# Half-length transforms and GpSimd work in the neighbourhood heads of a two-block transformer kernel

### What is the reference?

```python
def long_conv(u, k, skip):
    L = u.shape[1]
    U = jnp.fft.rfft(u32, n=2 * L, axis=1)
    K = jnp.fft.rfft(k, axis=0)
    y = jnp.fft.irfft(U * K[None], n=2 * L, axis=1)[:, :L]
    return (y + u32 * skip.astype(jnp.float32)).astype(u.dtype)

def hyena_mixer(z, short_w, short_b, f_w1, f_b1, f_w2, f_b2, f_w3, f_freq, skip):
    ...                                   # z = h @ w_in, 3 x 512 channels
    z = zp[:, :-2] * short_w[0] + zp[:, 1:-1] * short_w[1] + zp[:, 2:] * short_w[2] + short_b
    v, x1, x2 = jnp.split(z, 3, axis=-1)
    filt = hyena_filters(L, f_w1, f_b1, f_w2, f_b2, f_w3, f_freq)
    y = x1 * long_conv(v, filt[:, 0], skip[0])
    y = x2 * long_conv(y, filt[:, 1], skip[1])
    return y

hy = hyena_mixer(z[..., :3 * C_HYENA], ...)
na = neighborhood_attention(q, k, v, k_ctx, v_ctx, rpb)      # 16 heads of 32
x = x + gt1 * (jnp.concatenate([hy, na], axis=-1) @ w_mix_out[i])
```

### Which lines change?

It splits tokens into even and odd ones. One transform of 128 frequencies is taken of each, and the 256 frequencies are the sum and the difference of the two, so the table `y_dft` has one tile of frequencies where it had two. ScalarE copies the odd half from PSUM (`conv_keep`, and `spectrum_kept` for the filters), VectorE forms sum and difference in `conv_spectrum`, and GpSimd does so for the filters (`mix_filters`) and, on the way back, for the products (`mix_sides`). A `w_in` feature block is multiplied in two halves, in different heads where `Z_FIRST` and `Z_HEAD` differ. GpSimd makes the low parts of six weight blocks in the loop (`split_low`) where VectorE made them. The loads of `mix_out` are issued at later heads, and the last forward, back and output turns stand at other heads.

```diff
-Z_BANK = (5, 6, 7, 5, 7, 7)
-TOKEN_BANK = (7, 7, 5, 7)
-FORWARD_BANK = (5, 6, 5, 6)
-BACK_BANK = (5, 6, 5, 5)
-Z_HEAD = (0, 1, 3, 6, 8, 10)
-TOKEN_HEAD = (1, 2, 7, 9)
-FORWARD_HEAD = (2, 5, 9, 12)
-BACK_HEAD = (4, 7, 11, 13)
+Z_BANK = (5, 7, 7, 5, 7, 7)
+TOKEN_BANK = (6, 5, 6, 5)
+BACK_BANK = (7, 7, 7, 5)
+Z_FIRST = (0, 1, 3, 6, 9, 12)
+Z_HEAD = (0, 2, 4, 7, 10, 13)
+TOKEN_HEAD = (1, 3, 6, 9)
+FORWARD_HEAD = (2, 4, 8, 10)
+BACK_HEAD = (5, 8, 11, 14)
...
-                elif h in (5, 7, 10, 12):
-                    load("mix_out", (5, 7, 10, 12).index(h))
+                elif h in (7, 9, 12, 15):
+                    load("mix_out", (7, 9, 12, 15).index(h))
...
+            def mix_filters(o):
+
+                pool.wait_ge(hy_act, 14 + 4 * o)
+                nc.gpsimd.tensor_tensor(y_k[:, o, :, 1, :], y_k[:, o, :, 0, :], y_odd[o], ALU.subtract)
+                nc.gpsimd.tensor_tensor(y_k[:, o, :, 0, :], y_k[:, o, :, 0, :], y_odd[o], ALU.add
+                                        ).then_inc(filters_mixed, 1)
+
+            def mix_sides(s):
+
+                pool.wait_ge(conv_y, s + 1)
+                nc.gpsimd.tensor_tensor(z_sd[:, :, 0, :], z_y[:, :, 0, :], z_y[:, :, 1, :], ALU.add)
+                nc.gpsimd.tensor_tensor(z_sd[:, :, 1, :], z_y[:, :, 0, :], z_y[:, :, 1, :], ALU.subtract
+                                        ).then_inc(sides_mixed, 1)
+
+            def split_low(n):
+
+                b = FIRST_BLOCK["w_in"] + n + AHEAD
+                for h in range(2):
+                    m = 2 * b + h
+                    pool.wait_ge(split_ready, m)
+                    pool.wait_ge(hi_ready, m + 1)
+                    nc.gpsimd.tensor_tensor(w_lo[:, m % SPLIT, :], raw(SLOT_OF[b])[:, h * HALF:(h + 1) * HALF],
+                                            w_hi[:, m % SPLIT, :].bitcast(F32), ALU.subtract).then_inc(split_ready, 1)
...
             for h in range(NH):
                 if h + 1 < NH:
                     nat_bias(h + 1)
                 nat_masked(h)
+                if h < 2:
+                    mix_filters(h)
+                if h - 3 in FORWARD_HEAD:
+                    mix_sides(FORWARD_HEAD.index(h - 3))
+                if h - 3 in Z_HEAD:
+                    split_low(6 + Z_HEAD.index(h - 3))
+            split_low(11)
...
             def filter_spectrum(i):
 
                 o, part, f = i // 4, i % 4 // 2, i % 2
-                for t in range(TT):
-                    src = y_h[:, t, 2 * o + 1, :] if part else y_sum[:, o, t, :]
-                    last = mm(ps[:, SPECTRUM_BANK[i], :], y_dft[:, part, t, f * P:(f + 1) * P], src,
-                              start=t == 0, stop=t == TT - 1)
-                last.then_inc(hy_pe, 1)
+                src = y_h[:, f, 2 * o + 1, :] if part else y_sum[:, o, f, :]
+                mm(ps[:, SPECTRUM_BANK[i], :], y_dft[:, part, f, :], src, start=True, stop=True).then_inc(hy_pe, 1)
...
             def conv_forward(s):
...
                 for part in range(2):
-                    for f in range(2):
-                        for t in range(TT):
-                            last = mm(ps[:, FORWARD_BANK[s] + part, f * T:(f + 1) * T],
-                                      y_dft[:, part, t, f * P:(f + 1) * P], z_u[:, t, :], start=t == 0, stop=t == TT - 1)
+                    for t in range(TT):
+                        last = mm(ps[:, 5 + part, t * T:(t + 1) * T], y_dft[:, part, t, :], z_u[:, t, :],
+                                  start=True, stop=True)
                 last.then_inc(conv_f, 1)
 
             def conv_back(s):
 
-                pe.wait_ge(conv_y, s + 1)
...
+                pe.wait_ge(sides_mixed, s + 1)
...
                 for c in range(2):
-                    for part in range(2):
-                        for f in range(2):
-                            last = mm(ps[:, BACK_BANK[s], c * T:(c + 1) * T], z_y[:, part, f, c * P:(c + 1) * P],
-                                      y_dft[:, 2 + part, f, :], start=part == 0 and f == 0, stop=part == 1 and f == 1)
+                    for t in range(TT):
+                        for part in range(2):
+                            last = mm(ps[:, BACK_BANK[s], c * T + t * P:c * T + (t + 1) * P],
+                                      z_sd[:, part, t, c * P:(c + 1) * P], y_dft[:, 2 + part, t, :],
+                                      start=part == 0, stop=part == 1)
                 last.then_inc(conv_t, 1)
...
+                if h in Z_FIRST:
+                    z_half(Z_FIRST.index(h), 0)
+                if h in FORWARD_HEAD:
+                    conv_forward(FORWARD_HEAD.index(h))
+                if h in BACK_HEAD:
+                    conv_back(BACK_HEAD.index(h))
                 if h in Z_HEAD:
-                    z_block(Z_HEAD.index(h))
-                elif h in FORWARD_HEAD:
-                    conv_forward(FORWARD_HEAD.index(h))
-                elif h in BACK_HEAD:
-                    conv_back(BACK_HEAD.index(h))
+                    z_half(Z_HEAD.index(h), 1)
...
+            def conv_keep(s):
+
+                act.wait_ge(conv_f, s + 1)
...
+                nc.scalar.activation(z_eo[:, 0, :, :], ps[:, 5:7, T:2 * T], ACT.Copy).then_inc(conv_kept, 1)
...
             def conv_spectrum(s):
 
                 o, half = s // 2, s % 2
-                dve.wait_ge(conv_f, s + 1)
+                dve.wait_ge(filters_mixed, o + 1)
+                dve.wait_ge(conv_kept, s + 1)
+                if s:
+                    dve.wait_ge(conv_t, s)
+                V.tensor_tensor(z_sd[:, :, 0, :], ps[:, 5:7, 0:T], z_eo[:, 0, :, :], ALU.add)
+                V.tensor_tensor(z_sd[:, :, 1, :], ps[:, 5:7, 0:T], z_eo[:, 0, :, :], ALU.subtract
+                                ).then_inc(waves_mixed, 1)
+                dve.wait_ge(waves_mixed, s + 1)
...
-                if h - 1 in Z_HEAD:
-                    ahead("w_in", 6 + Z_HEAD.index(h - 1))
                 if h in Z_HEAD:
                     z_sides(Z_HEAD.index(h))
...
+            dve.wait_ge(split_ready, 2 * (FIRST_BLOCK["mix_out"] + AHEAD))
             ahead("mix_out", 0)
```

More of the change, by code:

```diff
@@ L285, in build @@
         y_k = carve(0, 2, 2, 2, HC)
-        y_dft = carve(4096, 4, 2, T)
+        y_dft = carve(4096, 4, 2, P)
+        z_eo = carve(5120, 2, 2, T)
         y_win = carve(3072, TT, HC)
@@ L290, in build @@
         y_sum = carve(14336, 2, TT, HC)
+        z_sd = work[:, :, 512:1024].rearrange("p t (f c) -> p t f c", f=2)
+        y_odd = (carve(5120, 2, HC), work[:, :, 512:1024])
         f_norm = sb("f_norm", [P, 3, 8])
@@ L463, in build @@
         conv_f, conv_y, conv_t, conv_out = sem("conv_f"), sem("conv_y"), sem("conv_t"), sem("conv_out")
+        conv_kept, waves_mixed, sides_mixed, filters_mixed = (sem("conv_kept"), sem("waves_mixed"), sem("sides_mixed"),
+                                                              sem("filters_mixed"))
         routed, route_exp = sem("routed"), sem("route_exp")
@@ L1320, in _, with z_half @@
                          for t in range(TT)]
[L1322 to L1334, removed]
+            def z_half(i, f):
+                if f == 0:
+                    if i < 2:
+                        pe.wait_ge(proj_saved.sem, proj_saved.after("w_in", 7 + 2 * i))
+                    elif i == 2:
+                        pe.wait_ge(proj_saved.sem, proj_saved.after("w_in", 11))
+                    elif i == 3:
+                        pe.wait_ge(waves_mixed, 2)
+                    else:
+                        pe.wait_ge(conv_out, 2 * i - 4)
+                w = cut_block("w_in", 6 + i)
+                for k in range(KD):
+                    last = mm3(ps[:, Z_BANK[i], f * T:(f + 1) * T], column_tile(w, k, slice(f * P, (f + 1) * P)), x_all(k),
+                               k == 0, k == KD - 1)
+                if f:
+                    last.then_inc(split_free, 2)
             def conv_turn(s):
                 half = s % 2
[L1339 to L1342, removed]
+                if s < 2:
+                    pe.wait_ge(proj_saved.sem, proj_saved.after("w_in", 10 + s))
+                else:
                     pe.wait_ge(conv_out, 2 * (s - 1))
+                if s:
+                    pe.wait_ge(waves_mixed, s)
                 for t in range(TT):
@@ L1346, in conv_turn @@
                         last = nc.tensor.transpose(ps[:, TOKEN_BANK[s], t * T + c * P:t * T + (c + 1) * P],
-                                                   z[:, 2 * half + c, t * P:(t + 1) * P], ident)
+                                                   z[:, 2 * half + c, t:T:2], ident)
                 last.then_inc(transposed.sem, 1)
@@ L1352, in conv_forward @@
                 pe.wait_ge(tok_saved, s + 1)
[L1353 to L1357, removed]
+                if s == 0:
+                    pe.wait_ge(proj_saved.sem, proj_saved.after("w_in", 10))
+                elif s == 2:
+                    pe.wait_ge(proj_saved.sem, proj_saved.after("w_in", 13))
+                else:
```

(79 more changed lines are left out.)

### Where does the old version spend its time?

The page is one execution under the profiler, slowest core; times in us unless marked ns, Lnnn a source line. Parts: engine busy times, 40 slices in busy tenths (PEclk is TensorE's granted clock), DMA queues, the critical chain, the costliest instruction groups (busy, mean ns, idle before and its releaser), DMA issues.

```text
span 2448.3 us, 35271 instructions
## 1 busy us (share of the span) xinstructions
PE 2398.7 (98%) x12646; PEld 2025.8 (83%) x12646; DVE 1919.3 (78%) x2284; ACT 1480.9 (60%) x1808; POOL 108.7 (4%) x157
## 2 busy tenths in 40 slices
PE   8999999999989999999999999999999999999998
PEld 8787889999977788887788878888888888888886
DVE  6667876555578687487897489999999999999998
ACT  4455443555554444465544368787878787878786
POOL 0000000000010001131110000000000000000000
PEclk9999999999999999999999999999999999999999
DMA  6446765656567653585896269898989899999995
GB/s 257 162 178 222 257 242 182 192 167 165 162 148 278 258 206 101 121 126 167 309 375 240 91 251 372 340 367 339 369 343 365 343 365 347 362 350 358 355 354 231
DMA packets 101809, 637.63 MB, mean 260 GB/s; under 512 B 12282, under 2 KB 13749, under 8 KB 33680
## 3 DMA queue, kind: packets, MB, share of 16 engines
q1 hardware_dynamic: 81216, 561.26, 61.0%
q0 software_dynamic: 20496, 75.01, 12.2%
HBM read 630.65 MB, written 1.14 MB: 258 GB/s over the span
## 4 chain that ended last, share of the span: by engine, by line
PE 90%; DVE 6%; ACT 2%; issue 1%; DMA 0%; DVEq 0%; SPq 0%; ACTq 0%
PE ps L730 27%; PE ps L732 26%; PE ps L731 26%; PE ps L880 1%; DVE w_lo L2250 1%; PE ps L967 1%; PE ps L1109 1%; ACT w_hi L1655 1%; PE ps L1251 1%; PE ps L754 1%; PE ps L1136 1%; PE ps L1120 1%; PE ps L1494 1%; ACT hid L2055 1%; DVE h_lo L2964 1%
## 5 line engine op out<-in xcount | busy, mean ns | idle before, releaser
L2250 DVE TENSOR_TENSOR w_lo<-raw,w_hi 128x1024 fp32r<-128x1024 f32 x721 | 877.0, 1231 | 408.0 <-ACT w_hi L1655 381.7
L1655 ACT ACTIVATE w_hi<-raw 128x1024 fp32r<-128x1024 f32 x721 | 755.6, 1059 | 622.9 <-PE ps L732 616.3
L730 PE MATMUL ps<-w_hi,x_hi 128*128 128x512 f32 (+1 forms) x1936 | 742.3, 383 | 8.5 <-DVE x_lo L2267 4.0
L732 PE MATMUL ps<-w_hi,x_lo 128*128 128x512 f32 (+1 forms) x1936 | 725.8, 375 | 0.0
L731 PE MATMUL ps<-w_lo,x_hi 128*128 128x512 f32 (+1 forms) x1936 | 724.9, 374 | 0.0
L730 PEld LDWEIGHTS ps<-w_hi,x_hi 128*128 128x128 f32 x1936 | 365.3, 189 | 91.8 <-issue 17.8
L732 PEld LDWEIGHTS ps<-w_hi,x_lo 128*128 128x128 f32 x1936 | 365.3, 189 | 67.0
L2250 DVE TENSOR_TENSOR w_lo<-big,w_hi 128x1024 fp32r<-128x1024 f32 x336 | 404.3, 1223 | 19.7
L731 PEld LDWEIGHTS ps<-w_lo,x_hi 128*128 128x128 f32 x1936 | 365.8, 189 | 61.9 <-issue 1.2
L1655 ACT ACTIVATE w_hi<-big 128x1024 fp32r<-128x1024 f32 x336 | 357.8, 1065 | 96.2 <-PE ps L732 96.2
L730 PE MATMUL ps<-w_hi,h_hi 128*128 128x512 f32 x760 | 297.3, 391 | 1.2
(11 more groups left out here) (417 smaller groups left out, 2132.5 us busy)
## 6 DMA issues: line engine op xcount, KB each, us to landing
raw<-in_stream SPq DMA_DIRECT2D x361, 1024.0 KB, 4.8
big<-in_stream SPq DMA_DIRECT2D x168, 1024.0 KB, 4.8
big<-in_w_ada POOLq DMA_DIRECT2D x48, 1024.0 KB, 7.6
big<-bias_rows POOLq DMA_DIRECT2D x16, 384.0 KB, 6.5
n_rows<-in_na_rpb POOLq DMA_DIRECT2D x32, 96.0 KB, 5.9
ln_gb<-in_ln_gain POOLq DMA_DIRECT2D x4, 512.0 KB, 5.7
ln_gb<-in_ln_bias POOLq DMA_DIRECT2D x4, 512.0 KB, 6.9
ln_gb<-gate_rows POOLq DMA_DIRECT2D x4, 512.0 KB, 4.7
```

The lines of the kernel that those rows point to most:

```text
L730: mm(dst, lhs[0], rhs[0], start=start, stop=False)
L732: return mm(dst, lhs[1], rhs[0], start=False, stop=stop)
L1655: nc.scalar.activation(w_hi[:, m % SPLIT, :], raw(SLOT_OF[b])[:, h * HALF:(h + 1) * HALF], ACT.Copy).then_inc(hi_ready, 1)
L2250: V.tensor_tensor(w_lo[:, m % SPLIT, :], raw(SLOT_OF[b])[:, h * HALF:(h + 1) * HALF], w_hi[:, m % SPLIT, :].bitcast(F32), ALU.subtract).th ...
```

### What were the times without the change?

| | |
|---|---|
| time, median of 3 runs | 2449.62 us (2448.68 to 2449.68) |
| profiled execution, span | 2448.3 us |
| mean granted TensorE clock over the span | 0.988 |
| TensorE matmul busy | 2398.7 us (98%) |
| VectorE busy | 1919.3 us (78%) |
| ScalarE busy | 1480.9 us (60%) |
| GpSimd busy | 108.7 us (4%) |
| chain that ended last | TensorE 90%, VectorE 6%, ScalarE 2%, issue 1% |

### Faster or slower?

Change in run time: +0.31%.

| | before | after |
|---|---|---|
| median | 2449.62 us | 2458.30 us (2454.42 to 2459.41) |
| ratio after to before | | 1.0031, 95% interval 1.0022 to 1.0041 |
| profiled execution, time and span | 2448.3 us (span) | 2459.41 us, span 2457.5 us |
| head loop, first to last head (ScalarE's first copy of the mix) | 1027.9 to 1140.1 us: 112.2 us | 1028.1 to 1147.6 us: 119.5 us |

What follows compares the result with a forecast made beforehand. The prediction took TensorE as the limit or nearly so, with VectorE close behind in the head loop. From 2449.6 us it took 8 for the spectra and 10 for the loop, giving about 2431 us, likely between 2420 and 2448.

Steps and rivals of the forecast that it cites:

- the spectra's share lies on a full TensorE, so I take all 8 us: Filter spectra's stretch: TensorE busy for all 86 us, so halving 16.6 us of matmuls takes about 8 us off the time.
- the 10 us of the loop: Head loop: with less work on TensorE and VectorE, and new work on GpSimd counted against it, 10 us of gain.
- VectorE's release: Head loop: VectorE gives up 12 low parts, 16 us, takes 5.5 us of new operations, and no longer holds the loop.
- TensorE's (14 us): Head loop: TensorE's work shrinks by 14 us, 7.3 in forward and some 7 in back transforms.
- earlier back turns should also shorten the thin last 25 us: End of the head loop: halved blocks and earlier back turns shorten the last 25 us; no separate size given.
- its way to the other side: Head loop: GpSimd, holding masks behind low parts and sums, stretches it some 20 us, to about 2461; chance of slower 0.08.
- The matmuls' savings in busy time: TensorE's busy time: about 8.3 us less in the spectra, 7.3 less forward and some 7 less back.
- GpSimd's price of a low part: Head loop: a low part of 1024 elements takes GpSimd an estimated 2.8 us, so 12 of them cost 34 us.
- VectorE's work gets dearer where GpSimd runs: Head loop: low parts on VectorE look dearer where GpSimd runs; no separate size given.

### Why was the prediction wrong?

The measured 2458.3 us lies 27 us above the predicted 2431. The loop over the heads, which was to become 10 us shorter and became 7.3 us longer, makes up 17 of them; the spectra, which were to give 8 us and gave 1.2, make up 7.

**What failed first: "the spectra's share lies on a full TensorE, so I take all 8 us".** TensorE counted as busy for all 86 us of that stretch, and still the matmuls taken out of it hardly came off the time. With half of the spectra's matmuls (and half of the loop's) left out of the kernel before, the first head's mix was copied at 1027.8 us, before at 1027.9 (from the work ahead of the spectra to there 1.4 us were saved), and the kernel took 2450.9 us against 2450.4 on the same chip (ratio 0.9996, interval 0.9985 to 1.0007). Two things took the time back. The first is the clock, for which the prediction had no term. These are slices of 4 us of the kernel before and then of the kernel after: stretch, length, busy us and count of TensorE, its weight loads, VectorE, ScalarE and GpSimd, and then the granted clock, DMA share and GB/s.

```profile
940.00:944.00 4.00, 4.00 (x7) 1.93 (x7) 3.46 (x11) 1.52 (x5) 0.91 (x1) 0.50 0.09 1
944.00:948.00 4.00, 4.00 (x24) 2.77 (x24) 1.84 (x3) 1.12 (x2) 0.00 (x0) 0.91 0.03 0
948.00:952.00 4.00, 4.00 (x22) 2.57 (x20) 3.07 (x7) 1.49 (x3) 0.00 (x0) 1.00 0.00 0
```

```profile
940.00:944.00 4.00, 4.00 (x11) 2.70 (x12) 3.49 (x9) 2.31 (x6) 0.31 (x1) 0.50 0.00 0
944.00:948.00 4.00, 4.00 (x17) 3.23 (x15) 3.20 (x6) 1.25 (x3) 0.60 (x1) 0.50 0.12 1
948.00:952.00 4.00, 4.00 (x20) 4.00 (x20) 1.21 (x3) 0.18 (x1) 0.00 (x0) 0.50 0.00 0
```

Before, the clock was back at 0.91 (2.4 GHz, but for a part of the slice) from 944 us; after, it stayed at 0.50 (1.2 GHz) to 952 us, and the matmuls and transposes between the spectra took 3.41 and 3.65 us where they had taken 1.84 and 1.94. TensorE did less and took nearly as long for it. In both, 48 matmuls of a single column each were running when it fell. The second is a new wait of 2.0 us for ScalarE's copy of a spectrum, ahead of the next projection block. In two executions of changed kernels whose clock came back sooner (0.91 in the mean of 930 to 970 us, against 0.79 to 0.86), 4.9 us were saved up to the loop, in the others 1.2 to 2.0: about 5 us were there, and the clock mostly kept them. Why it came back at different times is not settled. The Trainium skill, page "Perfetto Trace Analysis", section "Identifying the Most-Contended Engine", says that TensorE's matmul busy share is not a good measure of how close a kernel is to roofline, the chip's peak, and asks for the weight loads' busy share, among others, in its place. The trace bears out the first half (86.0 us busy, and half of the spectra gone with 1.4 us of gain); the weight loads' share, 72.1 of the 86.0 us, would not have warned here either.

**What failed second: the 10 us of the loop.** The prediction took VectorE's release (16 us of low parts given up, 5.5 us of new work) and TensorE's (14 us) for the loop's length. TensorE gave up its share, but it was not what the loop waited for: in the chain that ended last through the loop of the kernel before (1028 to 1140 us), its pieces add up to some 7 of 112 us, VectorE's to some 72 and ScalarE's to some 20. Half of the transforms left out of the kernel before shortened the loop by only 2.2 us. VectorE was in that chain, but giving up its low parts did not shorten it: with these low parts alone moved to GpSimd in the kernel before, VectorE was busy 9 us less and the loop changed by 0.2 us. With the change VectorE's release was not even there. Its busy time in the loop fell by 1.5 us, since the transform's operations on pieces of 128x512 went from 17.2 to 23.5 us and operations beside a busy GpSimd became dearer (the gate's products of SBUF inputs from 3.5 to 7.1 us, the output's low parts from 1.5 to 4.7). These numbers speak for a loop that hangs on the exchange between the engines, head by head, and not on the work of one of them; both releases at once, without the rest of the change, were not run.

**What failed third: "earlier back turns should also shorten the thin last 25 us".** The diff puts them later. The last back turn stands at head 14 (before 13), the last block of Hyena features ends at head 13 (before 10), and the low parts of the mixer's output are taken at heads 14 and 15 (before 12 and 14). The last two heads took 16.4 us from mix to mix where they had taken 9.2. Moving these turns one head earlier gave no loop back (119.0 us); what stands ahead of the scales there counts, as told next.

**Why it became slower: two pieces of work that stand in order ahead of what a head waits for.** This is the main cause of the measured loss: the loop became 7.3 us longer (119.5 us against 112.2), and with both parts undone together (bias loads issued by SyncE, the output's low parts taken behind the scales) it was back at 112.0 us, and the time level with before (1.0003, interval 0.9993 to 1.0012): 2451.99 us against the change's 2458.30, at like mean granted clocks (0.982 to 0.985 and 0.983 to 0.985). The clock fell in the loop as well, to a mean of 0.90 from 0.95 before. With both parts undone it was at 0.91 and the loop short all the same, so the clock alone does not make the difference. Whether it holds back a gain below 112 us was not tested.

*On GpSimd, bias loads behind low parts.* GpSimd loads the attention's bias of each head and adds the mask. Bias loads and GpSimd's low parts make up 14.7% and 12.0% of the chain that ended last through the loop of the kernel after. A piece of it, 1034 to 1050 us (start, length):

```profile
1034.42 2.37 POOL w_lo L719
1036.79 0.07 issue
1036.86 2.40 POOL w_lo L719
1039.26 0.59 POOL n_rows L687
1039.85 8.73 DMA n_rows<-in_na_rpb
1048.58 0.07 issue
1048.65 1.45 POOL n_rows L695
```

The load of a bias (L687) is issued only behind two low parts, takes 8.7 us, and its mask (L695) ends last; the head it holds up took 11.0 us where it had 7.4. With the loads issued by SyncE and all else as changed that head took 6.7 us, the loop was 4.2 us shorter and the ratio 1.0014. The order alone is not enough: with the same low parts on GpSimd in the kernel before, the loop stayed at 112.4 us. It costs with the changed dealing of turns over the heads; what in it makes the difference was not tested. The prediction had named GpSimd's masks as its way to the other side and priced it at 20 us of loop, with a chance of 0.08 for a slower kernel; it was right in kind and too dear in size.

*On VectorE, the output's low parts ahead of the last scales.* The scales are the reciprocals of the softmax sums, which VectorE spreads over the channels of each head and TensorE transposes. This is the end of the low parts and scales of head 14 before:

```profile
1136.08 0.76 DVE L2945 TENSOR_TENSOR x_lo<-big,x_hi 128x256 fp32r<-128x256 f32 x2 [1.28 <-ACT x_hi L2049]
1137.58 0.66 PE L1420 MATMUL ps<-sq,n_scale 128*128 128x128 f32 x4 [1.14 <-DVE n_scale L2979]
```

VectorE, GpSimd, ScalarE and TensorE near the end of the loop, kernel after, timeline (start, length):

```profile
1137.62 1.99 ACT L1700 ACTIVATE w_hi<-raw 128x1024 fp32r<-128x1024 f32 x2
...
1138.80 4.83 POOL L719 TENSOR_TENSOR w_lo<-raw,w_hi 128x1024 fp32r<-128x1024 f32 x2 [4.80 <-ACT w_hi L1700]
1139.51 0.71 ACT L2105 ACTIVATE x_hi<-big 128x256 fp32r<-128x256 f32 x2
1139.95 3.97 DVE L3012 TENSOR_TENSOR x_lo<-big,x_hi 128x256 fp32r<-128x256 f32 x2 [1.47 <-ACT x_hi L2105]
...
1143.84 0.24 DVE L3044 RECIPROCAL a_stat<-a_stat 128x16 f32<-128x16 f32 x1
1144.11 0.50 DVE L3046 COPY n_scale<-a_stat 128x256 f32<-128x256 f32 x2
...
1144.75 1.09 PE L1461 MATMUL ps<-sq,n_scale 128*128 128x128 f32 x4 [6.33 <-DVE n_scale L3046]
```

ScalarE first cuts a late weight block (w_hi), then the output (x_hi); VectorE waits for that, and its two low parts (x_lo) take 3.97 us beside GpSimd's 4.83 us where two took 0.76 us before. The scales come behind them, and TensorE waits 6.3 us, before 1.1. The order was the same before; what is new is that GpSimd's low parts hold these up. With the output's low parts moved behind the scales (and one PSUM bank changed, whose wait of 6.3 us only came back under another name) the last head took 4.1 us where the change had 7.4, and the loop was 3.8 us shorter. The time, level with before (1.0005, interval 0.9991 to 1.0018), shows less: six of its ten executions ran at a higher mean granted clock (0.987 to 0.989) than any of the change. Moved one head earlier but still ahead of the scales, the low parts kept the loop at 119.0 us.

**What was right.** The matmuls' savings in busy time (6.8, 5.8 and 9.4 us for an expected 8.3, 7.3 and 7), GpSimd's price of a low part (2.41 us for an estimated 2.8), and that VectorE's work gets dearer where GpSimd runs. The added sums and differences cost the loop nothing in sum: without them it stayed at 119.6 us.

### What carries over to other kernels?

A busy share, even 100%, does not say that what is taken off an engine comes off the time: leave half of its work out, look for the chain through the stretch, and look at the granted clock, before counting its savings. Work moved to an idle engine joins that engine's order: look at what is issued behind it there (a load that another engine will wait for can cost its whole landing time), and keep what the next step waits for ahead of what nobody awaits yet. Read the tables of the diff before counting on a turn being earlier.

### What was not expected of the hardware?

VectorE's operations with both inputs in SBUF were held up by GpSimd's elementwise work: a low part of 128x256 took up to 2.56 us beside GpSimd's 2.4 us operations, and 0.42 us before; the gate's products went from 0.48 to 0.92 us in the mean. A copy of the scales took 2.15 us beside it where it had taken 0.29 (last turns one head earlier). The Trainium skill, page "SBUF — State Buffer", section "SBUF: two separate sides", says that the two engines share one pair of ports as an exclusive lock for a whole instruction. The trace agrees: the output's two low parts (x_lo) ended at 1141.4 and 1143.9 us, each 0.3 us behind one of GpSimd's (1141.1 and 1143.6 us).

The granted clock can take back what fewer matmuls save. In the stretch of the spectra it stood at 0.50 for some 10 us before and for some 17 us after, so that less TensorE work took nearly the same time (24.1 us from the matmuls of single columns to the next projection before, 23.1 us after). With half of the transforms left out of the kernel before, four executions at a mean granted clock of 0.985 to 0.988 took 2444.5 to 2446.3 us and six at 0.983 and 0.984 took 2450.8 to 2453.2.
